# Early rounding of two thirds of layer 0's expert weights, kept attention weights, and rows beside the sum, in a two-layer network on eight cores

## The diff under test

Layer 0's second and third weight tables (`moe_w` 1 and 2: the second half of gate and up, and down) are rounded to bf16 in a new DRAM buffer `w0_scr`, 128 transfers that each read 1 MB and write 0.5 MB. The first 34 experts' are issued on GpSimd among the mixer's weight loads, the other 30 in the routing stage. An expert block then issues two weight transfers in place of three, one of float32 (1 MB read) and one of bf16 (1 MB read); the expert stage's first weight transfer waits for all of the rounding. The second is awaited before the fifth gate and up matmul and no longer before the down product. In attention the query weights are loaded once into `a_wA`, and the output weights once into space that was free (`mod`, `g2row`, `kept`); the selector tiles that VectorE copied for the mask matmul are replaced by a broadcast column of the identity. The rows for keys and the first half of layer 1's rows are computed beside the layer 0 sum; the second half comes after attention. The sum's gathers go singly through a ring of 16 rows with a wait for each, and the final norm follows each tile of the layer 1 sum in the same stage. The rounding for layer 1 keeps its 64 transfers with the rows in another order.

```diff
+YS = 16
...
+    ewb0 = nc.dram_tensor("w0_scr", [64 * 128, 4096], BF16, kind="Internal").ap()
+    ewb = nc.dram_tensor("w_scr", [64 * 384, 2048], BF16, kind="Internal").ap()
...
+    def half_rows(w_ap, b_ap, spec):
...
+    class Rows:
+        def load(self, e, j):
+
+            b = j % 2
+            if j >= 2:
+                e.wait_ge(pe_mod.h, pe_mod.at((self.m, j - 2)))
+            e.dma_start(out=self.wbuf[b][:], in_=self.halves[j][0]).then_inc(w_in[b].h, w_in[b].dma((self.m, j)))
...
     def cast_experts(e, first, count):
 
         for x in range(first, first + count):
-            e.dma_start(out=ewb[x * 384:(x + 1) * 384, :], in_=ew1_d[x * 384:(x + 1) * 384, :]).then_inc(cast_out.h, cast_out.dma(x))
+            e.dma_start(out=ewb[x * 384:(x + 1) * 384, :].rearrange("(p k) c -> k p c", k=3),
+                        in_=ew1_d[x * 384:(x + 1) * 384, :].rearrange("(p k) c -> k p c", k=3)).then_inc(cast_out.h, cast_out.dma(x))
+
+    def cast_first(e, first, count):
+
+        for x in range(first, first + count):
+            for i in range(2):
+                e.dma_start(out=ewb0[x * 128:(x + 1) * 128, i * 2048:(i + 1) * 2048], in_=ew_d[1 + i][x * 128:(x + 1) * 128, :]).then_inc(
+                    cast0_out.h, cast0_out.dma((x, i)))
...
                         e.dma_start(out=wch[n % NCH][:], in_=src).then_inc(gw_in[n % NCH].h, gw_in[n % NCH].dma((kind, G, c)))
+
+                        if n in (2, 10, 26, 42):
+                            cast_first(e, (2, 10, 26, 42).index(n) * 6, 6)
+                        if n in (6, 14, 18, 22, 30, 34, 38, 46, 50, 54):
+                            cast_first(e, 24 + (6, 14, 18, 22, 30, 34, 38, 46, 50, 54).index(n), 1)
...
+                    if li == 0:
+                        cast_first(e, 34, 30)
...
-                        for i in range(3):
-                            sem_ = ld_gu[s] if i < 2 else ld_dn[s]
-                            e.indirect_dma_start(out=ring[:, s * SLOT + i * 2048:s * SLOT + (i + 1) * 2048], out_offset=None, in_=ew_d[i],
-                                                 in_offset=IndirectOffsetOnAxis(ap=ix, axis=0), bounds_check=last_w, oob_is_err=False).then_inc(
-                                sem_.h, sem_.dma((li, b, i)))
+                        e.indirect_dma_start(out=ring[:, s * SLOT:s * SLOT + 2048], out_offset=None, in_=ew_d[0],
+                                             in_offset=IndirectOffsetOnAxis(ap=ix, axis=0), bounds_check=last_w, oob_is_err=False).then_inc(
+                            ld_gu[s].h, ld_gu[s].dma((li, b, 1)))
+                        e.indirect_dma_start(out=ring[:, s * SLOT + 2048:(s + 1) * SLOT], out_offset=None, in_=ewb0,
+                                             in_offset=IndirectOffsetOnAxis(ap=ix, axis=0), bounds_check=last_w, oob_is_err=False).then_inc(
+                            ld_dn[s].h, ld_dn[s].dma((li, b, 2)))
 
                     def gather(b):
                         e.indirect_dma_start(out=hg[b % 4][:], out_offset=None, in_=h_dram,
@@ -1036,6 +1081,10 @@
 
 
                     e.wait_ge(dve_ix.h, dve_ix.at((li, "clear")))
+                    if li == 0:
+                        e.wait_ge(cast0_out.h, cast0_out.at((63, 1)))
+                    else:
+                        e.wait_ge(cast_out.h, cast_out.at(63))
...
+                            if li == 0 and kc == 4:
+                                e.wait_ge(ld_dn[s].h, ld_dn[s].at((li, b, 2)))
...
                     def down(b):
                         s = b % RS
-                        if li == 0:
-                            e.wait_ge(ld_dn[s].h, ld_dn[s].at((li, b, 2)))
...
     def sum_phase(li):
 
+
+
+        halves = []
+        if li == 0:
+            halves = (half_rows(kv_ada_w_d, kv_ada_b_d, [(4, None), (3, 4)])
+                      + half_rows(ada_w_d[1][:, 0:3 * D], ada_b_d[1:2, 0:3 * D], [(1, None), (0, 2), (2, None)]))
         with ExitStack() as st:
...
-            ybt = [st.enter_context(nc.sbuf_tensor("m%d_ybt%d" % (li, i), [128, 8, D], F32)) for i in range(2)]
+            ybt = st.enter_context(nc.sbuf_tensor("m%d_ybt" % li, [128, YS, D], F32))
...
+                        for k in range(8):
+                            n = 8 * t + k
+                            if n >= YS:
+                                e.wait_ge(dve_acc.h, dve_acc.at((li, n - YS)))
+                            e.indirect_dma_start(out=ybt[:, n % YS, :], out_offset=None, in_=ybuf,
+                                                 in_offset=IndirectOffsetOnAxis(ap=dst[:, t, k:k + 1].bitcast(U32), axis=0),
+                                                 bounds_check=last_y, oob_is_err=False).then_inc(y_in[n % YS].h, y_in[n % YS].dma((li, n)))
+                        if t < len(halves):
+                            rows.load(e, t)
...
+                    def result(t):
+                        e.wait_ge(act_rs.h, act_rs.at(("f", t)))
+                        e.reciprocal(out=rs[:, t:t + 1], in_=rs[:, t:t + 1]).then_inc(dv.h, dv.up())
...
+                        if li == 0 and t - 2 in rows.folded:
+                            rows.fold(e, t - 2)
+                        e.wait_ge(x_in[t % 4].h, x_in[t % 4].at((li, t)))
                         for k in range(8):
+                            n = 8 * t + k
+                            e.wait_ge(y_in[n % YS].h, y_in[n % YS].at((li, n)))
+                            e.scalar_tensor_tensor(out=x_tok[:, t, :], in0=ybt[:, n % YS, :], scalar=w8[:, t, k:k + 1], in1=x_tok[:, t, :],
+                                                   op0=ALU.mult, op1=ALU.add).then_inc(dve_acc.h, dve_acc.tick((li, n)))
+                            e.wait_ge(dve_acc.h, dve_acc.at((li, n)))
+                        if li == 1 and t == 0:
+                            e.wait_ge(act_b.h, act_b.at(("final", 1)))
+                        if li == 1 and t:
+                            result(t - 1)
...
-            mods(2, ada_w_d[1], ada_b_d[1:2, :], 6 * D, [(1, None), (0, 2), (2, None), (4, None), (3, 3), (5, None)])
...
+                half = [mod[:, 3:5, :].rearrange("p a n -> p (a n)").bitcast(BF16).rearrange("p (k n) -> p k n", k=8),
+                        g2row[:].bitcast(BF16).rearrange("p (k n) -> p k n", k=4), kept[:, 1024:2048].bitcast(BF16).rearrange("p (k n) -> p k n", k=4)]
+                wO = [[half[0][:, kc, :] for kc in range(8)], [half[1 + kc // 4][:, kc % 4, :] for kc in range(8)]]
...
-                sel = [kept[:, 1024 + i * 512:1536 + i * 512].bitcast(BF16).rearrange("p (n j) -> p n j", n=8) for i in range(2)]
...
+                        e.dma_start(out=wA[:], in_=wqv).then_inc(w_in[0].h, w_in[0].dma("q"))
+                        e.dma_start(out=half[0], in_=wov[:, :, 0:512]).then_inc(w_in[1].h, w_in[1].dma(("o", 0)))
+                        e.dma_start(out=half[1], in_=wov[:, 0:4, 512:1024]).then_inc(w_in[2].h, w_in[2].dma(("o", 1)))
+                        e.dma_start(out=half[2], in_=wov[:, 4:8, 512:1024]).then_inc(w_in[3].h, w_in[3].dma(("o", 2)))
                         for G in range(NGR):
-                            for i in range(2):
-                                if G:
-                                    e.wait_ge(pe_o.h, pe_o.at(("a", G - 1, 1, i)))
-                                e.dma_start(out=wA[:, :, i * 512:(i + 1) * 512], in_=wqv[:, :, i * 512:(i + 1) * 512]).then_inc(
-                                    w_in[i].h, w_in[i].dma(("q", G)))
-                            for i in range(2):
-                                e.wait_ge(pe_q.h, pe_q.at((G, i * 4 + 3)))
-                                e.dma_start(out=wA[:, :, i * 512:(i + 1) * 512], in_=wov[:, :, i * 512:(i + 1) * 512]).then_inc(
-                                    w_in[2 + i].h, w_in[2 + i].dma(("o", G)))
-                            cast_experts(e, (14, 17, 21, 26, 32, 40, 48, 56)[G], (3, 4, 5, 6, 8, 8, 8, 8)[G])
+                            if G:
+                                e.wait_ge(pe_o.h, pe_o.at(("a", G - 1, 1, 1)))
+                            cast_experts(e, (14, 18, 23, 29, 37, 46, 55, 62)[G], (4, 5, 6, 8, 9, 9, 7, 2)[G])
...
                             if masked:
-                                e.wait_ge(dve_sel.h, dve_sel.at(("h", G, h)))
+                                n = h * 8 + jt // 2
                                 e.wait_ge(act_g.h, act_g.at((G, 1)))
-                                r = e.matmul(ps[bank][:, q0:TG], lhsT=sel[h % 2][:, jt // 2, :], rhs=maskT[:, q0:TG], start=False, stop=True)
+                                r = e.matmul(ps[bank][:, q0:TG], lhsT=ident_b[:, n:n + 1].to_broadcast([128, 128]), rhs=maskT[:, q0:TG], start=False, stop=True)
...
                                         r = e.matmul(ps[2 + dh][:, :], lhsT=hT[:, kc, tt * 128:(tt + 1) * 128],
-                                                     rhs=wA[:, kc, dh * 512:(dh + 1) * 512], start=kc == 0, stop=kc == KC - 1)
```

(74 more changed lines are left out.)

132 lines of the change are left out of this document (75 added, 57 removed).

## What the kernel has to compute

```python
def reference(x, c, ...):
    kv = None
    for i in range(2):
        sh1, sc1, g1, sh2, sc2, g2 = ada(c, ada_w[i], ada_b[i], 6)   # silu(c) @ w + b, split
        h = modulate(rmsnorm(x, norm_mix[i]), sh1, sc1)
        if i < 1:
            y = gmlp_mixer(h, a_w_in[i], ...)     # gelu(h @ w_in), gating over chunks of 128, @ w_out
        else:
            kv = shared_kv(x, c, kv_norm, kv_ada_w, kv_ada_b, kv_w_k, kv_w_v)
            y = moba_mixer(h, b_w_q[0], b_w_o[0], *kv)   # own block of 256 and the 3 best past blocks
        x = x + g1 * y
        h = modulate(rmsnorm(x, norm_ffn[i]), sh2, sc2)
        x = x + g2 * moe(h, ...)                  # 64 experts, 8 for each token, and a shared expert
    return rmsnorm(x, final_norm)

# moe, for each block of 128 rows sorted by expert e:
#   (silu(xb @ w_gate[e]) * (xb @ w_up[e])) @ w_down[e];  y = y_pad[dest] * w_sorted; summed by token
```

## Baseline

| | |
|---|---|
| median of 3 runs | 5502.9 us |
| lowest, highest | 5501.88, 5522.88 us |
| profiled execution's own time | 5513.03 us |
| its span (slowest core, core 3) | 5511.5 us |
| spans of the eight cores | 5314.9 to 5511.5 us |
| PE, PEld, DVE busy | 3235.2, 1645.1, 2001.5 us |
| ACT, POOL busy | 1490.0, 1586.6 us |
| first and last weight gather, layer 0 | 1020.5, 2355.0 us |
| first and last weight gather, layer 1 | 4239.7, 5158.6 us |
| first gather of the layer 0 sum | 2402.8 us |

### Profiler output for the unedited kernel

How to read it: one execution, slowest core, us unless ns; L and a number is a source line. 1 busy time by engine, 2 the same in 40 slices (tenths; PEclk the granted TensorE clock), 3 DMA queues, 4 the chain that set the end, 5 groups by cost and what they waited for, 6 DMA issues and landing times. The chain is left out here.

```text
span 5511.5 us, 69267 instructions; the slowest of 8 cores (5314.9 to 5511.5 us)
## 1 busy us (share of the span) xinstructions
PE 3235.2 (59%) x18292; PEld 1645.1 (30%) x18292; DVE 2001.5 (36%) x3719; ACT 1490.0 (27%) x2969; POOL 1586.6 (29%) x1622
## 2 busy tenths in 40 slices
PE   3888754566666666620286544567835778777500
PEld 1333322223333332310152323445522333334200
DVE  1233236343222222237320312222275533334366
ACT  1444220111212112200141434456720222223201
POOL 0000000355555555536200000000001333434353
PEclk6778755677777767865576666677856787999855
DMA  8244450587898985268798999998613888885486
GB/s 154 31 62 62 66 101 35 127 201 179 192 202 193 207 189 137 77 226 282 147 134 120 122 123 126 117 112 111 113 50 122 268 276 262 265 276 203 164 302 236
DMA packets 370417, 877.67 MB, mean 159 GB/s; under 512 B 111692, under 2 KB 218828, under 8 KB 358805
## 3 DMA queue, kind: packets, MB, share of 16 engines
q0 software_dynamic: 294176, 612.11, 58.3%
q1 hardware_dynamic: 75894, 261.14, 12.3%
HBM read 1585.13 MB, written 335.54 MB: 348 GB/s over the span
## 5 line engine op out<-in xcount | busy, mean ns | idle before, releaser
L1092 PE MATMUL ps<-m_ring,m_hgT 128*128 x3072 | 914.2, 451 | 85.1 <-ACT m_hgT L1140 73.2
L1114 PE MATMUL ps<-m_ring,m_hidT 128*128 x1536 | 485.9, 448 | 466.4 <-DVE m_hidT L1165 355.5
L1028 POOL DMA_INDIRECT m_ring<-moe_w,kept x576 | 575.9, 1000 | 523.1 <-PE ps L1114 368.8
L1172 DVE TENSOR_TENSOR m_yout<-ps,g2row 128x512 f32<-128x512 f32 x768 | 502.3, 687 | 574.1 <-PE ps L1114 486.2
L1092 PEld LDWEIGHTS ps<-m_ring,m_hgT 128*128 128x128 bf16 x3072 | 338.3, 110 | 616.9 <-issue 525.8
L1148 ACT ACTIVATE m_sg<-ps 128x256 f32<-128x256 f32 x384 | 147.5, 384 | 1380.6 <-PE ps L1092 936.6
L1140 ACT ACTIVATE m_hgT<-ps 128x1024 bf16<-128x1024 bf16 x384 | 393.3, 1024 | 386.2 <-PE ps L1081 177.7
L1158 DVE TENSOR_TENSOR m_hid<-m_sg,ps 128x256 bf16<-128x256 f32 x384 | 161.6, 421 | 898.5 <-ACT m_sg L1148 606.1
L1230 DVE SCALAR_TENSOR_TENSOR x_tok<-m_ybt,kept,x_tok 128x1024 f32<-128x1024 f32 x256 | 328.8, 1284 | 218.0 <-DMA m_ybt<-y_scr,kept 193.5
L1508 ACT ACTIVATE kept<-ps 128x256 bf16<-128x256 f32 (+1 forms) x1152 | 375.3, 377 | 108.0 <-PE ps L1403 56.3
L1219 POOL DMA_INDIRECT m_ybt<-y_scr,kept x256 | 284.9, 1113 | 264.9 <-DVE x_tok L1230 135.0
(11 more groups left out here) (261 smaller groups left out, 4402.5 us busy)
## 6 DMA issues: line engine op xcount, KB each, us to landing
y_scr<-m_yout SPq DMA_DIRECT2D x384, 512.0 KB
w_scr<-moe_w POOLq DMA_DIRECT2D x64, 1536.0 KB, 62.7
wbuf<-ada_w POOLq DMA_DIRECT2D x24, 1024.0 KB, 11.3
g_w<-a_w_in POOLq DMA_DIRECT2D x32, 512.0 KB, 6.4
g_w<-a_w_out POOLq DMA_DIRECT2D x32, 512.0 KB, 5.7
x_scr<-x_tok SPq DMA_DIRECT2D x32, 512.0 KB, 2.9
x_tok<-x_scr SPq DMA_DIRECT2D x32, 512.0 KB
a_wA<-b_w_q POOLq DMA_DIRECT2D x16, 1024.0 KB, 30.7
```

The lines of the kernel that those rows point to most:

```text
L1028: e.indirect_dma_start(out=ring[:, s * SLOT + i * 2048:s * SLOT + (i + 1) * 2048], out_offset=None, in_=ew_d[i], in_offset=IndirectOffsetO ...
L1092: r = e.matmul(ps[2 + b % 2][:, :], lhsT=hgT[b % 2][:, kc, :], rhs=w, start=kc == 0, stop=kc == KC - 1)
L1114: r = e.matmul(ps[6 + dh][:, :], lhsT=hidT[b % 2][:, f * 128:(f + 1) * 128], rhs=w, start=f == 0, stop=f == 1)
L1172: e.tensor_tensor(out=yout[b % 2][:, dh * 512:(dh + 1) * 512], in0=ps[6 + dh][:, :], in1=row(5, dh * 512, (dh + 1) * 512), op=ALU.mult).th ...
```

## On the chip

The edit saved 5.1% of the run time.

| | before | after |
|---|---|---|
| median of 4 runs | 5509.32 us | 5228.59 us |
| lowest, highest | 5501.88, 5522.88 us | 5211.41, 5240.68 us |
| profiled execution: own time, span | 5513.03, 5511.5 us | 5239.85, 5237.9 us |
| granted clock, cores 0 to 3; 4 to 7 | 0.711; 0.788 | 0.793; 0.798 |

The ratio is 0.9485 (95% interval 0.9446 to 0.9525): 281 us less. A stage ends where the next one's first transfer is issued (router weights, first weight gather, first result gather, the first write of the value tile, first query weights, and so on).

What follows compares the result with a forecast made beforehand. Layer 0's experts, the largest stage, were held bound by indirect transfers and bytes read, not matrix work. The terms -250 + 40 + 80 - 130 - 50 - 30 gave -340, so 5165 us, between 5020 and 5360.

Steps and rivals of the forecast that it cites:

- Layer 0's experts: Layer 0's expert stage: a block goes from 7.1 to 5.8 us over 192 blocks, 250 us less.
- the number of indirect transfers: Layer 0's experts: the count is part of a block's price, at over 1.2 us of GpSimd for each transfer.
- the mixer 40 us: Mixer: over half of the DMA engines' time is idle, so the early rounding there adds only 40 us.
- The late start of the experts: Routing of layer 0: rounding the last 30 experts needs about 270 us in some 200, so experts start 80 us later.
- 130 us for attention: Attention: without repeated weight loads and PE's 123 us of waiting, and with less traffic, 130 us less.
- 50 for the rows moved beside the sum: Layer 0 sum: rows taken out of their own stages save about 125 us and cost the sum 75, 50 less.
- The rows beside the sum: Layer 0 sum: the added rows cost it about 75 us, as its transfers already fill the DMA engines.
- The final norm: End of the kernel: the separate norm costs over 31 us behind the last sum and most goes, 30 less.
- The strongest way to a slower kernel: Rounding stalls mixer and routing for 560 us, blocks reach only 6.7 us: about 5770 us; slower had chance 0.04.

## Looking back

### Why the prediction came out as it did

The kernel became 281 us faster (ratio 0.9485); I had forecast 340 less, 5165 us, and measured was 5229. The main cause is that attention keeps its query and output weights: with those loads alone put back in every group, the kernel took 5513 to 5558 us against 5485 to 5535 of the kernel before on the same chip, ratio 1.0037 with an interval of 0.9931 to 1.0144, and keys, values and attention grew from 1112 to 1124 us to 1434. With the old order of rows in the rounding transfers as well, the two stages took 1274 us, as much as before the change (1273), against 1079 on the same chip with the old order and the weights kept. Several terms of the sum were off, in both directions; that the total came within 64 us is in part luck.

Layer 0's experts. I said that a block would go from 7.1 to 5.8 us, 250 us less. By the profiles of before and after the median is 189 less (1294 to 1105 us), and core by core 167 to 218; with the early rounding alone taken out of the changed kernel the stage took 1353 us against 1082 and 1103 on the same chip, 250 to 271. The 5.8 us was met (1105 us are 5.75 a block). The 7.1 was too high a start: it was read on the slowest core, whose clock was 0.71 (1382 us, which is 7.2 a block), where the median of eight cores was 6.7. The reason holds in part. I took the number of indirect transfers for a part of the price. With four of them and the new, lesser bytes, PE issued 1529 matmuls in 400 us on core 4 in the middle of the stage, against 1531 with three transfers and 1240 to 1298 with four and the old bytes: there it is the bytes. In the last part, where most weight transfers are skipped, four transfers gave 443 and 444 matmuls in 100 us on core 7, with old and new bytes, and three gave 507: there it is the count.

The price of the rounding. I charged the mixer 40 us; it paid 81, and 90 to 108 against the kernel with the early rounding taken out, twice my figure. The DMA engines' idle share of 0.72 there looked like free room, but with the rounding they were 95% busy from 500 to 600 us, and PE's waits for the mixer's own weights, issued in the same GpSimd queue behind bursts of rounding, rose from 14 to 76 us on core 5 and from 1 to 81 on core 1. The late start of the experts was put at 80 us and took 97. The size was right, in part by luck. I expected the experts to wait until the last rounding was done, and on core 5 it had landed by 1145 us; the first gather came at 1157, and what came last before it was routing's own work, slowed by its stores of token rows, which took 13.4 us to land on core 5 and not 2.0, and 2.0 again with the early rounding taken out; VectorE waited 77 us for them in place of 5. With the rounding written to two contiguous buffers they took 41.4 us, VectorE waited 257, and routing lasted 500 us, though the DMA engines were done with the rounding near 1150 us, as in the changed kernel.

So the part of the change that its words put first earns less than I forecast (130 us): by the profiles of before and after the mixer, routing and experts together fell by 4 to 47 us, core by core. Where it was taken out, on another occasion, it had earned 6 to 52 us on cores 4 to 7 and 140 to 155 on the slower cores 0 to 3, and without it the changed kernel took 5310 and 5364 us, about 180 less than the kernel before on the same chip and not 281. Why the halves differ so is open.

Attention and the rows. I had 130 us for attention and 50 for the rows moved beside the sum, 180 together, and the stages from the sum to attention gave 179 (4, 76 and 99). The total is right and its parts are not. I took PE's 123 us of waiting for query weights as the size of the gain; keeping the weights is worth 195 us with the old order of rows and over 310 with the new. With the old order the DMA engines are full from 3000 to 3500 us whether the weights are kept or not (1.00 and 0.99 busy), so a load that is not made speeds up the rounding too; by estimate the 28 MB that are no longer loaded are 175 us of DMA time. Against that stands a cost I had not named: the rows that now come after attention wait in GpSimd's queue behind the last rounding transfers, and PE is idle over 119 us on core 1. With ten experts' rounding moved into routing, attention went from 855 to 758 us and routing from 246 to 291, so about 50 us of it can be had. The rows beside the sum were charged 75 us. The sums of layer 0 took 265 us alone before the change and 301 with ten half rows beside them, 36 more; the four half rows that had followed them alone cost 41, so the stage seems unchanged (306 to 302).

That a load stands behind what its queue was given earlier is what the Trainium skill says in DMA: Bandwidth & Descriptors, section "Two DMAs through the same engine are not ordered": within one queue of one DMA engine descriptors start in order. The traces agree: with the weights reloaded and the new order of rows PE waited up to 107.5 us at a time for them, behind a group's rounding transfers, of which seven take 103 us.

The final norm. I gave it 30 us; the last sum with it went from 306 to 258 us, 48 less. The norm itself went from 43 us behind the last sum to 7, so 36 of it; the sums, now with single gathers and a wait for each, went from 262 to 251 us, 11 more that I had left out.

The strongest way to a slower kernel, rounding that stalls mixer and routing for its full 560 us, came to 178 us of stall and a block well under 6.7 us, so it did not come near.

### What to carry to other kernels

Bulk traffic that nobody waits for can cost its neighbours in three ways, and each is to be looked for before the kernel is built. A load behind it in the same queue waits for all of it. Where the DMA engines are full, every other byte moved beside it delays its end, so the wait seen for one load (123 us here) understates what removing the load is worth (195 to 310 us). And a small store from another engine lands later (13 or 41 us in place of 2 here), which stretches a stage that reuses its buffers after each store. Moving conversion work into a stage with idle DMA engines is worth its gain minus these delays. When a stream is moved forward or lengthened, look at what was queued behind its last element. And a time for a block is to be read on several cores: the slowest one's was 7.2 us where the median was 6.7.

### What the runs showed of the hardware

The order of rows in a rounding transfer changed its packets but not its rate. Between 2650 and 2750 us on core 5, the DMA view of the kernel before and then of the changed kernel (busy tenths in 40 slices; packets and bytes):

```profile
DMA  4949495969997999969594949593949797997979
...
DMA packets 454, 11.08 MB, mean 111 GB/s; under 512 B 112, under 2 KB 112, under 8 KB 112
```

```profile
DMA  7899999999999999999999984333333333333310
...
DMA packets 13050, 11.06 MB, mean 111 GB/s; under 512 B 10364, under 2 KB 10364, under 8 KB 13048
```

454 packets and 13,050 packets moved the same 11 MB in the same 100 us. With the small packets all engines start together and then about a third of them work on alone at 66 GB/s, while GpSimd can issue nothing for 96 us; with the large ones it issued 14 transfers in 7.2 us. The Trainium skill, in Perfetto Trace Analysis, section "DMA Optimizations", says that larger DMAs saturate HBM bandwidth better. Here the transfers kept their 1.5 MB and only their packets shrank, and from DRAM to DRAM with a conversion the rate was 111 GB/s either way; no run varies the size of these transfers.

The other surprise: a store of 256 KB issued by SP took 2.0 us to land in routing before the change (core 5; 2.0 to 4.3 over the cores), 12.5 to 13.5 us beside the rounding that GpSimd had issued (medians of each core, 13.4 on core 5), and 41.4 to 41.8 us when that rounding went into two contiguous buffers in place of alternate halves of one row. Routing took 247, 344 and 498 us, as medians of the eight cores. That another engine issued the stores did not spare them; why the contiguous target costs three times as much was not looked for.
